# Four x buffers, early rotary tables and V kept in SBUF for the first head pair of an encoder block

**Profiler page.** The page is one execution under the profiler, slowest core; times in us unless marked ns, Lnnn a source line. Parts: engine busy times, 40 slices in busy tenths (PEclk is TensorE's granted clock), DMA queues, the critical chain, the costliest instruction groups (busy, mean ns, idle before and its releaser), DMA issues.

```text
span 2339.3 us, 36672 instructions; the slowest of 8 cores (2293.9 to 2339.3 us)
## 1 busy us (share of the span) xinstructions
PE 2124.5 (91%) x12464; PEld 1039.9 (44%) x12464; DVE 1040.0 (44%) x1480; ACT 823.6 (35%) x1352; POOL 672.4 (29%) x673
## 2 busy tenths in 40 slices
PE   4777788768988887999999999999999999999898
PEld 2333444335554553444444444444444444444343
DVE  4554867634864563423423422432432432431424
ACT  4445777414344363222322321321321331330322
POOL 4441323754466323202302401401401400400301
PEclk9988989889998998999999999999999999999999
DMA  7635998587767648744655565565574674464543
GB/s 213 194 86 140 184 225 169 120 145 167 159 146 163 135 127 280 218 172 145 190 223 163 168 242 166 154 242 143 170 250 154 144 274 154 135 239 160 147 154 99
DMA packets 155973, 406.92 MB, mean 174 GB/s; under 512 B 77072, under 2 KB 101648, under 8 KB 126992
## 3 DMA queue, kind: packets, MB, share of 16 engines
q1 hardware_dynamic: 82000, 350.55, 45.1%
q0 software_dynamic: 6208, 37.23, 11.1%
q10 hardware_dynamic: 67584, 16.79, 4.6%
HBM read 370.44 MB, written 67.11 MB: 187 GB/s over the span
## 4 chain that ended last, share of the span: by engine, by line
PE 73%; DMA 8%; issue 5%; DVE 4%; ACT 3%; POOL 3%; SPq 3%; DVEq 0%; ACTq 0%; POOLq 0%
PE bank L1097 19%; PE bank L1111 19%; PE bank L1125 5%; PE bank L1135 4%; PE bank L1058 4%; PE bank L1063 4%; DMA s_cs<-cs_keep 3%; PE bank L947 3%; PE bank L857 2%; PE bank L1071 2%; PE bank L933 2%; PE bank L867 2%; DMA y_keep<-s_yst 2%; SPq L507 2%; DVE s_bz L1429 1%
## 5 line engine op out<-in xcount | busy, mean ns | idle before, releaser
L1111 PE MATMUL bank<-s_slot,s_uT 128*128 128x512 bf16 x2048 | 443.3, 379 | 0.0
L1097 PE MATMUL bank<-s_cT,s_slot 128*128 128x512 bf16 x1792 | 387.9, 379 | 0.0
L1111 PEld LDWEIGHTS bank<-s_slot,s_uT 128*128 128x128 bf16 x2048 | 200.4, 98 | 241.6
L790 POOL TENSOR_SCALAR s_stat<-s_stat 128x1 f32<-128x1 f32 x96 | 27.7, 289 | 950.3 <-ACT s_junk L1316 947.4
L1603 DVE TENSOR_TENSOR s_uT<-s_sg 128x512 bf16<-128x512 f32 x256 | 177.2, 692 | 269.2 <-ACT s_sg L1349 269.2
L1316 ACT ACTIVATE s_junk<-s_hh 128x1024 bf16<-128x1024 f32 x96 | 101.3, 1055 | 547.4 <-DVE s_hh L1581 513.5
L1581 DVE TENSOR_TENSOR s_hh<-bank,s_hh 128x512 f32<-128x512 f32 x128 | 88.3, 690 | 417.0 <-PE bank L1111 373.6
L1097 PEld LDWEIGHTS bank<-s_cT,s_slot 128*128 128x128 bf16 x1792 | 175.3, 98 | 211.4
L1349 ACT ACTIVATE s_sg<-bank 128x512 f32<-128x512 f32 x256 | 152.8, 597 | 302.1 <-PE bank L1097 298.6
L709 POOL TENSOR_TENSOR s_AB<-s_t 128x512 bf16<-128x512 f32 x96 | 170.3, 1795 | 172.3 <-DVE s_t L1487 132.4
L933 PE MATMUL bank<-s_aT,s_wdl 128*128 128x512 bf16 x768 | 194.0, 400 | 18.1 <-DVE s_t L1487 13.4
(11 more groups left out here) (105 smaller groups left out, 2657.5 us busy)
## 6 DMA issues: line engine op xcount, KB each, us to landing
s_slot<-wSb SPq DMA_DIRECT2D x192, 1024.0 KB, 6.2
wSb<-wS POOLq DMA_DIRECT2D x24, 1024.0 KB, 13.4
s_cs<-cs_keep SPq DMA_DIRECT2D x48, 512.0 KB, 6.2
s_xb<-x SPq DMA_DIRECT2D x32, 512.0 KB, 5.1
s_hh<-x SPq DMA_DIRECT2D x8, 2048.0 KB, 16.9
out<-s_hh SPq DMA_DIRECT2D x32, 512.0 KB, 8.9
s_bias<-rpbx SPq DMA_DIRECT2D x8, 1472.0 KB, 15.9
aT_keep<-s_aT SPq DMA_DIRECT2D x8, 1024.0 KB, 8.4
```

The lines of the kernel that those rows point to most:

```text
L1097: m = e.matmul(bk[:, :], lhsT=wu[:, fc % 4, kc, :], rhs=(cT if g < NG - 1 else mxT)[:, kc, :], start=(kc == 0), stop=(kc == 7))
L1111: m = e.matmul(bks[tt][:, :], lhsT=uT[:, fc, tt * 128:(tt + 1) * 128], rhs=wd[:, k, :], start=(fc == 0), stop=(fc == 31))
```

**Timings so far.**

| | before |
|---|---|
| median time | 2335.88 us |
| the profiled execution's own time | 2340.39 us |
| its span, slowest core (core 7) | 2339.3 us |
| spans of the eight cores | 2293.9 to 2339.3 us |
| TensorE busy | 2124.5 us, 91% |
| VectorE, ScalarE, GpSimd busy | 1040.0, 823.6, 672.4 us |
| chain that ended last, by engine | TensorE 73%, DMA 8%, issue 5%, VectorE 4% |
| chain, the fetch of the tables (`s_cs<-cs_keep`) | 3% |
| 0 to 20 us: TensorE busy | 4.05 us |
| 200 to 220 us: TensorE busy, granted clock | 10.32 us, 0.75 |
| 340 to 400 us: TensorE busy, granted clock | 55.57 of 60 us, 0.97 |

**Computes.**

```python
a = rms_norm(h, g_mix)
qa, ka, va, qd, kd, vd, gate_na, gate_dil = split(a @ w_in)
y_na  = merge(neighborhood_attention(heads(qa, 8), heads(ka, 8), heads(va, 8), rpb))   # 64-wide grid, 8x16 window
y_dil = merge(dilated_attention(rotary(heads(qd, 12), positions),                      # groups (128,1),(512,4),(2048,16)
                                rotary(heads(kd, 12), positions), heads(vd, 12)))
mixed = sigmoid(gate_na) * (y_na @ w_branch_na) + sigmoid(gate_dil) * (y_dil @ w_branch_dil)
h = h + mixed @ w_out
h = h + square(relu(rms_norm(h, g_mlp) @ w_up)) @ w_down
h = h + sigmoid(rms_norm(h, g_ple) @ w_ple_gate) * (p @ w_ple_proj)
out = rms_norm(h, g_final)
```

**Change tried.** x gets four buffers in its ring, and the first eight tiles have a buffer each: four more buffers (`xe`) lie where the bias table of the first pair will be, so that its load moves behind the norms of the first eight tiles and onto GpSimd's queue. Transposes up to tile 19 use the output banks, V projections of blocks 0 to 2 the score banks. The copy of `aT` by column blocks (`aTb`) becomes a ring of six single blocks. Each eviction of V is split in two: the first pair's part goes straight into `vv`, the other three pairs' part to the staging tile for DRAM. The positions come in two transfers at the start, the table steps run between the first norms and in slots 1 to 3, the sines are computed in place after slot 3, and the tables are stored once for every residue, without the fourfold copies; each fetch for a chunk is then four transfers of 32 partitions in place of one of 128. ScalarE's Q eviction and VectorE's K eviction move by one step within the first eight slots. `gmix` is loaded as 128 ready rows.

```diff
+def x_buf(t):
+
+    return t if t < 8 else (t - 8) % 4
+
+
+def x_last(t):
+
+    return t - 8 if t < 12 else t - 4
...
+    gmix_d = din("gmix", [128, D], F32)
...
-    v_d = nc.dram_tensor("v_keep", [4, NG, 128, 768], BF16).ap()
-    cs_d = nc.dram_tensor("cs_keep", [NG, 4, 32, 2, 512], F32).ap()
+    v_d = nc.dram_tensor("v_keep", [3, NG, 128, 768], BF16).ap()
+    cs_d = nc.dram_tensor("cs_keep", [2, 4, 32, 2, 512], F32).ap()
...
+            with ExitStack() as pht:
+                ang = [sb(pht, f"ang{i}", [128, 512], F32) for i in range(2)]
+                rc = [sb(pht, f"rc{i}", [128, 512], F32) for i in range(2)]
...
+                with ExitStack() as phx:
+                    xe = [sb(phx, f"xe{i}", [128, D], F32) for i in range(4)]
...
-                vst = [sb(phn, f"vst{i}", [128, 4, 4, 192], BF16) for i in range(2)]
-                aTb = [sb(phn, f"aTb{i}", [128, 8, 4, 128], BF16) for i in range(2)]
+                vst = [sb(phn, f"vst{i}", [128, 3, 4, 192], BF16) for i in range(2)]
+                aTb = [sb(phn, f"aTb{i}", [128, 8, 128], BF16) for i in range(6)]
...
-                    xb = [sb(phf, f"xb{i}", [128, D], F32) for i in range(3)]
+                    xb = [sb(phf, f"xb{i}", [128, D], F32) for i in range(4)]
...
-        abk = Ring("aTb", 2, at)
+        abk = Ring("aTb", 6, at)
         SC, OB, PJ = 0, 3, 6
+
+        def t_ring(t):
+
+            return (OB, ob) if t < 20 else (PJ, pj)
+
+        def v_ring(n):
+
+            return (SC, sc) if n < 3 else (PJ, pj)
...
-                    i = xr.take(w, t)
-                    e.dma_start(out=xb[i][:], in_=x_d[t * 128:(t + 1) * 128, :]).then_inc(x_in[i].up(("x", t), by=16), 16)
+                    i = x_buf(t)
+                    w.wait_ge("free", "x", x_last(t))
+                    e.dma_start(out=xall[i][:], in_=x_d[t * 128:(t + 1) * 128, :]).then_inc(x_in[i].up(("x", t), by=16), 16)
...
-                w.wait_ge("pos_read", half - 1)
-                w.wait_ge("V_kept", 7)
-                w.wait_ge("projV", 7, 3)
-                for k in range(4):
-                    e.dma_start(out=posi[32 * k:32 * k + 32, :],
-                                in_=pos_d[0:1, 1024 * k + 512 * half:1024 * k + 512 * half + 512].partition_broadcast(32)).then_inc(
-                        pos_in.up(("pos", half), by=16), 16)
+                e.dma_start(out=posi[half][:], in_=pos_d[half]).then_inc(pos_in[half].up(("pos", half), by=16), 16)
 
             def keep_cs(half, tab):
                 w.wait_ge("cso", half, tab)
-                for q in range(4):
-                    src = cst_out[2 * half + tab][32 * q:32 * q + 32, :].unsqueeze(1).broadcast_to([32, 4, 512])
-                    e.dma_start(out=cs_d[2 * q + half, :, :, tab, :].rearrange("r f j -> f r j"), in_=src).then_inc(
-                        cso_out.up(("cs_kept",), by=16), 16)
+                e.dma_start(out=cs_d[half].rearrange("q f a j -> (q f) a j")[:, tab, :], in_=(rc, ang)[tab][half][:]).then_inc(
...
-                i = vr.take(w, c)
+                i = c % 6
+                w.wait_ge("free", "v", c - 6)
                 w.wait_ge("V_kept", n)
-                e.dma_start(out=vv[i][:, :, :], in_=v_d[p, n].rearrange("p (i f) -> p i f", i=4)).then_inc(vv_in[i].up(("vv", c), by=16), 16)
+                e.dma_start(out=vv[i][:, :, :], in_=v_d[p - 1, n].rearrange("p (i f) -> p i f", i=4)).then_inc(vv_in[i].up(("vv", c), by=16), 16)
...
-                    e.dma_start(out=cs[i][:, :, :], in_=cs_d[n].rearrange("r f a t -> (r f) a t")).then_inc(cs_in[i].up(("cs", dc), by=16), 16)
+                    for r in range(4):
+                        e.dma_start(out=cs[i][32 * r:32 * r + 32, :, :], in_=cs_d[n % 2, n // 2]).then_inc(cs_in[i].up(("cs", dc), by=16), 16)
...
             load_norm_x(0)
+            e.dma_start(out=gmix[:], in_=gmix_d[:, :]).then_inc(gmix_in.up(("gmix",), by=16), 16)
             e.dma_start(out=identb[:], in_=identb_d[:, :]).then_inc(ident_in.up(("ident",), by=16), 16)
-            e.dma_start(out=gmix[:], in_=grows_d[0:1, :].partition_broadcast(128)).then_inc(gmix_in.up(("gmix",), by=16), 16)
-            for t in range(1, 7):
+            for t in range(1, 8):
                 load_norm_x(t)
-            e.dma_start(out=cst[:], in_=cst_d[:, :]).then_inc(const_in.up(("const",), by=16), 16)
+                if t == 2:
+                    e.dma_start(out=cst[:], in_=cst_d[:, :]).then_inc(const_in.up(("const",), by=16), 16)
+                    load_pos(0)
+            load_pos(1)
             for m in range(N_NA + NLAG + 1):
                 if 2 <= m < 10:
                     keep_v(m - 2)
-                if m == 9:
-                    load_bias(1, 0)
-                if 3 <= m < 11:
-                    load_v(m - 3)
-                if m == 9:
-                    load_bias(1, 1)
                 if m == 10:
                     load_v(8)
                 if 10 <= m <= N_NA:
                     load_v(m - 1)
-                if m < 7:
+                if m in (9, 10):
+                    load_bias(1, m - 9)
+                if m < 6:
                     for j in range(4):
-                        load_norm_x(4 * (m + 1) + j + 3)
-                if m < 2:
-                    load_bias(0, m)
-                if m == 3:
+                        load_norm_x(4 * (m + 1) + j + 4)
+                        if m == 4 and j == 1:
+                            for half in range(2):
+                                for tab in range(2):
+                                    keep_cs(half, tab)
+                if m == 28:
+                    w.wait_ge("cs_kept")
                     e.dma_start(out=dmask[:], in_=dmask_d[:, :]).then_inc(dmask_in.up(("dmask",), by=16), 16)
-                if m in (10, 13):
-                    load_pos((m - 10) // 3)
...
-                if 18 <= m < 22:
-                    keep_cs((m - 18) // 2, m % 2)
...
+                w.wait_ge("cs_kept")
...
             def block_tokens(n, i):
+                k = abk.take(w, n, i)
                 if i == 0:
-                    abk.take(w, n)
                     for j in range(4):
                         w.wait_ge("aT", 4 * n + j)
                 src = aT[:, :, n * 512:(n + 1) * 512].rearrange("p k (r c) -> p k r c", r=8)
-                dst = aTb[abk.held(n)][:, :, i, :].rearrange("p k (r c) -> p k r c", r=8)
+                dst = aTb[k][:, :, :].rearrange("p k (r c) -> p k r c", r=8)
...
-                if t == 1:
+                if t == 0:
                     e.dma_start(out=wqk[0][:], in_=wN_d[0].rearrange("p (k n) -> p k n", k=8)).then_inc(wqk_in[0].up(("wqk", 0), by=16), 16)
-                if t == 4:
+                if t == 2:
                     e.dma_start(out=wv[:], in_=wNV_d.rearrange("p (k n) -> p k n", k=8)).then_inc(wv_in.up(("wv",), by=16), 16)
...
-                if m == 2:
+                if m in (1, 2):
+                    w.wait_ge("an", 7)
+                    e.dma_start(out=bias[0][:, m - 1], in_=rpbx_d[m - 1].rearrange("p (i c) -> p i c", i=4)).then_inc(
+                        bias0_in.up(("bias", 0), by=16), 16)
+                if m == 5:
                     e.dma_start(out=wqk[1][:], in_=wN_d[1].rearrange("p (k n) -> p k n", k=8)).then_inc(wqk_in[1].up(("wqk", 1), by=16), 16)
...
             def transpose_norm(t):
-                bk = banks[PJ + pj.take(w, "T", t)][:, :].bitcast(BF16)
+                first, ring = t_ring(t)
+                bk = banks[first + ring.take(w, "T", t)][:, :].bitcast(BF16)
...
             def proj_v(n, i):
-                bk = banks[PJ + pj.take(w, "V", n, i)]
+                first, ring = v_ring(n)
+                bk = banks[first + ring.take(w, "V", n, i)]
                 w.wait_ge("wv")
                 w.wait_ge("aTb", n, i)
                 for kc in range(8):
-                    m = e.matmul(bk[:, :], lhsT=aTb[abk.held(n)][:, kc, i, :], rhs=wv[:, kc, :], start=(kc == 0), stop=(kc == 7))
-                keys = [("projV", n, i)]
-                if i == 3:
-                    keys.append(("free", "aTb", n))
-                m.then_inc(pe_done.up(*keys), 1)
+                    m = e.matmul(bk[:, :], lhsT=aTb[abk.held(n, i)][:, kc, :], rhs=wv[:, kc, :], start=(kc == 0), stop=(kc == 7))
+                m.then_inc(pe_done.up(("projV", n, i), ("free", "aTb", n, i)), 1)
...
                 for kb in sorted({kb for _, kb, _, _ in pieces}):
-                    w.wait_ge("vv", 8 * p + kb)
+                    if p == 0:
+                        w.wait_ge("vv", kb, i)
+                    else:
+                        w.wait_ge("vv", 8 * p + kb)
                 for hi in range(2):
                     bk = banks[OB + ob.held("na", c, hi)][:, :].rearrange("p (r c) -> p r c", r=8)
                     for k, (c0, kb, r0, nr) in enumerate(pieces):
                         o = grid_cols(bk[:, r0:r0 + nr, :], i, "q")
```

(96 more changed lines are left out.)

**Effect.** Faster: a run takes 1.0% less time than it did.

The changed kernel is 1.0% faster: the ratio to the kernel before is 0.9899, with a 95% interval of 0.987 to 0.9928, about 23.6 us of 2335 us.

A forecast was written before the change was run, and what follows sets the result against it. TensorE was taken to set the time over the whole span but to be starved in the first 300 us; 41 us of gains less 7 us for table fetches gave 34 us less, 2302 us, range 2275 to 2333 us.

The forecast's parts named there:

- deeper x loads: At the start, eight x tiles in flight instead of three win back 14 of TensorE's 26.4 us wait for normalised tiles.
- banks and moved evictions: In the first slots, extra banks and earlier Q and K evictions win 12 of TensorE's 25.4 us wait for those evictions.
- V kept in SBUF and early tables: SBUF hand-over of V removes a 9.7 us wait; early sine tables win 5 us at 280 to 300 us.
- four-part fetches: In the dilated stage, three more issues per chunk cost 1.1 us per fetch, charged in six of 48 chunks: 7 us.
- The strongest way to the other side: In the dilated stage, the two-buffer fetch ends last in every chunk: 48 times 1.1 us, 55 us, leaving 2350 us.

**Why the prediction came out as it did.**

The prediction was 2302 us, 34 us less than before: 41 us to be won ahead of the dilated attention, and 7 us to be lost in it. The time fell inside the range, about 8 us above (2310.5 us is the middle of 2308.73 and 2312.3 us). The main cause of the small net gain is that fetching the cos and sin tables in four transfers in place of one took back 26.8 us of the 44.2 us won. Putting the four-part fetch alone into the old kernel lengthened the dilated stretch (from the first to the last score-times-V product of the dilated attention) from 364.6 to 384.7 us, and returning to one transfer in the new kernel shortened it from 391.4 to 366.2 us.

Step by step, with the median core (us gained):

| step of the sum | predicted | measured |
|---|---|---|
| deeper x loads; measured to the first V projection | 14 | 2.6 |
| banks and moved evictions; measured from there to the last V projection, with what the deeper loads gave after the start | 12 | 25.4 |
| V kept in SBUF and early tables, to the end of the neighbourhood attention | 14.7 | 16.2 |
| four-part fetches | -7 | -26.8 |
| between the two attentions, and after them | 0 | -3.8 |
| sum | 34 | 13.6 |

That the time came so near is in part luck. The first two steps missed by 11.4 us one way and 13.4 us the other, and nearly cancel. The fetches cost 19.8 us more than said, and about 10 us of that were made up by something the sum doesn't have: the time is that of the slowest core, which gained 23.6 us, while the median core gained 13.6 us in the profiles. In the profile before, the slowest core ended the neighbourhood attention 10 us behind the median, and the dilated attention 25 us behind; in the profile after, the slowest core ended the neighbourhood attention level with the median and the dilated attention 8 us behind. Why the cores drew closer was not tested.

**The start.** 14 us were expected from loading eight x tiles ahead in place of three, out of the 26.4 us that TensorE waits for normalised tiles. With all buffers but loads held to three tiles ahead, the new kernel started its first V projection 4.0 us later and ended its last 9.6 us later, and that wait was 34.5 to 42.8 us over the cores, so buffers were part of the limit; they were worth 9.6 us by the end of the first slots and not 14. That the wait is 26.4 us after the change as before does not show the contrary, since other waits ahead of it went (with the old banks put back it was 20.4 to 23.3 us). The loads at the start share the DMA engines, whose share rose from 0.69 to 0.89 in the first 20 us, and the weight loads moved forward as well: the sixth and seventh x tile landed at 26.8 and 28.9 us on core 7, against 22.4 and 23.7 us before, while the twelfth landed at 36.9 and not at 47.6 us. The chain of the changed kernel there (start us, us, what):

```profile
5.78 21.04 DMA s_xe<-x
```

A buffer was free and the load issued at 5.78 us; it was on its way for 21.04 us.

**The first slots.** 12 us were expected from more PSUM banks for the transposes and V projections and from earlier evictions of Q and K. The step was right in kind. The waits for Q and K evictions fell by 20 of 25.4 us. Giving the transposes and V projections the old two banks again delayed the last V projection by 10.3 us. With the 9.6 us of the deeper loads this makes 19.9 of the 28.0 us won by then; the rest was not taken apart, and the moved evictions were not run alone. The second eviction of each V block, for which the step held back, is cheap: TensorE waits 6.8 us for V evictions, 3.0 us more than before.

**V and tables.** Keeping V in SBUF was to remove a wait of 9.7 us, and the early tables to win 5 us at 280 to 300 us. The wait is gone, and at 280 to 300 us TensorE is busy for 5.63 us more. But the new kernel is some 28 us further on in that window, and no run changed one of the two alone; what is shown is the 16.2 us of both.

**The fetches.** This is the step that failed. It charged 7 us: three more issues of 0.38 us for each chunk, on the path in six chunks of 48. The number of chunks was near, the delay of each was not: five chunks were late on every core, and VectorE's waits for the tables rose from 11.9 to 35.5 us (medians over the cores), some 5 us and not 1.1 us for each of the five. In the median an issue takes 0.42 us, close to the 0.38 us. But beside the weight conversions, transfers of 1 MB that GpSimd issues, some took up to 5.6 us, so in those five chunks the four parts of a fetch went out over 3.5 to 6.5 us (medians) and the last landed 17 to 21 us after the first issue. What the step missed is that one transfer is either ahead of the next conversion or behind it (of the 40 fetches of these chunks on eight cores, 28 were ahead in the old kernel and landed within 9 us), while a transfer in four parts is usually both, and lands with its last part: all 40 were late in the new kernel. The trace before held a sign of it, as 12 of the 40 took 13 to 20 us there and the longest issue of a whole fetch took 7.96 us.

The records show the sharing. On core 0 of the new kernel 15 conversion packets of 32 KB started between 464 and 466 us and took 4.77 us each, while only 15 packets of 4 KB were moved for the fetch from 464 to 468 us. With the conversions moved apart, the stretch took 379.8 us, so they are part of the cost, and the waits that went came back in part at other chunks. The Trainium skill, "DMA: Bandwidth & Descriptors", section "Queues, rings and completion order", says that an engine takes turns among the queues and moves a whole packet from one before it goes on. The records fit turns of the queues: the conversion's 32 packets started in two rounds of 16, at 459.0 to 460.5 and 464.0 to 466.5 us; 64 packets of the fetch (two parts) started just before the first round or with it, 16 between the rounds or with the second, and the other 48 only from 469 us on. Two rounds of 4.8 us are 9.6 us of the 13.84 us that the last part took. The records do not name the engine of a packet, so one engine's turns are not shown; and a part does not wait a turn of its own, as the parts land two by two, 1 us apart.

**The strongest way to the other side**, in which every fetch ends last, did not happen: outside those five chunks and chunks 0, 9 and 10, nine tenths of the fetches of the new kernel land over 2 us before their tables are used, half of them over 6 us. (Chunk 9 was waited for on all eight cores before the change too.)

What stays open is the time of the new kernel with whole fetches and without the price of making a fourfold table for them: when the table was copied out fourfold in DRAM so that a fetch was one transfer again, the neighbourhood attention ended 24.9 us later, and the kernel took 0.9938 of the time before, against 0.9899 with four-part fetches.

**What to carry to other kernels.**

A transfer that is on time alone can be late when it is cut into parts, because each part stands in line by itself behind whatever large transfer is under way; look at where the other queues' big transfers are issued before a fetch is split. Where loads already keep the DMA engines busy, price more buffers by what the engines can still move: here eight tiles ahead in place of three were worth 4.0 us at the first V projection and 9.6 us at the last, of 14 us expected. And a gain of a stage should be followed to the next stage by its start and end on all cores, since the time alone would have shown only 1%, and core 0 alone would have shown VectorE's wait for the tables growing from 6.1 to 46.6 us where the median core has 11.9 to 35.5.

**What the runs showed of the hardware.**

- A transfer with four copies as its outermost dimension ran at a DMA share of 0.25 and 100 to 106 GB/s, and cost the kernel about 80 us. The Trainium skill, "DMA: Bandwidth & Descriptors", section "Why a DMA increments its semaphore by 16 and not by 1", says that the number of engines is the largest up to 16 that divides the slowest dimension of both sides; with four on the side that was read, the share of 0.25 agrees, and so do the four packets in flight.
- An issue on SyncE isn't of constant cost: for a part of a fetch 0.42 us in the median and up to 5.6 us beside weight conversions, and 24.15 us for two copies from DRAM to DRAM.
- Beside conversions of 1 MB, whose packets of 32 KB took 2.4 to 5.9 us each (core 0 of the new kernel, 440 to 860 us), a fetch of 512 KB in one transfer landed in 5 to 9 us in 28 of 40 cases and in 13 to 20 us in 12 (old kernel, the five chunks on eight cores). The same bytes in four parts took 17 to 21 us in all 40 (new kernel).
